# Two token mixers whose convolution work is laid out anew among the weight splits

### What does this kernel compute?

```python
def token_mixer(h, w_in, conv_a, conv_a_bias, ln_a_g, ln_a_b, w_a, conv_b, w_b, w_o):
    z = h @ w_in                                        # (256, 1024) @ (1024, 4608)
    a_val, a_gate, s_b, s_c, s_x, g_a, g_b = jnp.split(z, splits, axis=-1)
    a = a_val * jax.nn.sigmoid(a_gate)
    a = causal_dwconv(a, conv_a) + conv_a_bias          # 31 taps, 512 channels
    a = jax.nn.silu(layernorm(a, ln_a_g, ln_a_b))
    y_a = a @ w_a                                       # (256, 512) @ (512, 1024)
    u = causal_dwconv(s_c * s_x, conv_b)                # 3 taps, 512 channels
    y_b = (s_b * u) @ w_b                               # (256, 512) @ (512, 1024)
    merged = jax.nn.sigmoid(g_a) * y_a + jax.nn.sigmoid(g_b) * y_b
    return merged @ w_o                                 # (256, 1024) @ (1024, 1024)
```

### What does the change do?

- The 31-tap convolution's input is transposed between the two units of the third chunk (S_C) and not after the chunk; the banks are renamed to suit. The short convolution's input and its gate are transposed between the units of chunks S_B and G0.
- ScalarE's and VectorE's taps are dealt out in small counts between the splits; the `w_b` splits of ScalarE are queued before the LayerNorm.
- The short convolution accumulates in PSUM, in two groups of six taps after two different splits.
- GpSimd sums its two channel tiles and then makes three low splits (both of `w_b`, the second of `w_a`).
- The channel sums of the LayerNorm are pair-wise additions in place of reductions. The mean's matmul comes after the whole projection, the variance's inside the first unit of `w_b`. Normalising, SiLU and the split of its result go in two halves.

Cut to its core:

```diff
...
+        ACT_TAP_COUNTS = (5, 6, 5, 6, 6, 5, 6, 6, 5, 6, 6)
...
-        Z_BANKS = (0, 2, 4, 0, 2, 0, 2, 0, 2)
-        LN_BANK, CONV_BANK = 4, 5
+
+        Z_BANKS = (0, 2, 6, 0, 2, 0, 2, 0, 2)
+        SMALL_BANK, CONV_BANK = 4, 5
...
+                eng.wait_ge(tap_added, ACT_TAPS * (l + 1))
+                eng.tensor_tensor(pair_sum[:, :], conv_a[:, DVE_TILES, :], conv_a[:, DVE_TILES + 1, :],
+                                  ALU.add).then_inc(pair_sum_ready, 1)
+                for j in (U_WB, U_WB + 1, U_WA + 1):
+                    lo(Unit(LAYER_UNITS * l + j))
...
-                for j in range(8, 12):
+                hi(Unit(U + 7))
+                taps(ACT_TAP_COUNTS[0])
+                hi(Unit(U + 8))
+                from_z(l, S_C, ACT.Copy, lambda t: gates[:, t, 0:BANK], c_ready)
+                taps(ACT_TAP_COUNTS[1])
+                for j in range(9, 12):
                     hi(Unit(U + j))
-                    taps(TAPS_PER_UNIT)
-                from_z(l, S_B, ACT.Copy, lambda t: b_tok[:, t, :], b_ready)
+                    taps(ACT_TAP_COUNTS[j - 7])
...
-                for k in range(G0, NZ - 1):
-                    for j in range(2):
-                        hi(Unit(U + 2 * k + 2 + j))
-                        taps(TAPS_PER_UNIT)
+                hi(Unit(U + 12))
+                from_z(l, S_B, ACT.Copy, lambda t: b_tok[:, t, :], b_ready)
+                taps(ACT_TAP_COUNTS[5])
+                hi(Unit(U + 13))
+                taps(ACT_TAP_COUNTS[6])
+                for k in range(G0, NZ - 2):
                     at = (k - G0) * BANK
+                    hi(Unit(U + 2 * k + 4))
                     from_z(l, k, ACT.Sigmoid, lambda t: gates[:, t, at:at + BANK], gate_ready,
                            (v_ready, TT * (l + 1)) if k == G0 else (a_ready, TT * (l + 1)))
-                taps(ACT_TAPS)
+                    taps(ACT_TAP_COUNTS[2 * k - 3])
+                    hi(Unit(U + 2 * k + 5))
+                    taps(ACT_TAP_COUNTS[2 * k - 2])
+                assert made[0] == ACT_TAPS
+                hi(Unit(U + U_WB))
+                at2, at3 = 2 * BANK, 3 * BANK
+                from_z(l, NZ - 2, ACT.Sigmoid, lambda t: gates[:, t, at2:at2 + BANK], gate_ready)
+                hi(Unit(U + U_WB + 1))
 
                 eng.wait_ge(ub_ready, TT * (l + 1))
...
+                from_z(l, NZ - 1, ACT.Sigmoid, lambda t: gates[:, t, at3:at3 + BANK], gate_ready)
...
+                hi(Unit(U + U_WA))
                 eng.wait_ge(var_done, l + 1)
...
+                hi(Unit(U + U_WA + 1))
...
+                for half in range(2):
+                    eng.wait_ge(normed, 2 * l + half + 1)
...
+                    eng.wait_ge(lnsilu_ready, NC * l + 2 * half + 2)
+                    nc.scalar.activation(flat[:, BANK * half:BANK * (half + 1)], act[:, BANK * half:BANK * (half + 1)],
+                                         ACT.Copy).then_inc(branch_hi_ready[0], 1)
...
+
+                short = [(c, k) for pair in range(0, NC, 2) for k in range(KB) for c in (pair, pair + 1)]
...
+                        acc = ps[:, SMALL_BANK, SEQ * (c % 2):SEQ * (c % 2 + 1)]
...
+                            ins_ = nc.vector.tensor_scalar(acc, src, w, None, ALU.mult)
+                        else:
+                            ins_ = nc.vector.scalar_tensor_tensor(out=acc if k < KB - 1 else conv_b[:, c, :], in0=src,
+                                                                  scalar=w, in1=acc, op0=ALU.mult, op1=ALU.add)
...
-                for j in range(6, 9):
+                lo(Unit(U + 6))
+                conv_taps(4)
+                lo(Unit(U + 7))
+                conv_taps(4)
+                lo(Unit(U + 8))
+                conv_taps(5)
+                lo(Unit(U + 9))
+                conv_taps(2)
+                product(S_X, v_tok, gates[:, :, 0:BANK], c_ready, v_ready)
+                conv_taps(4)
+                for j in range(10, 13):
                     lo(Unit(U + j))
-                conv_taps(8)
-                lo(Unit(U + 9))
-                product(S_X, v_tok, gates[:, :, 0:BANK], c_ready, v_ready)
+                    conv_taps(6)
+                lo(Unit(U + 13))
+                conv_taps(3)
+                lo(Unit(U + 14))
+                short_taps(0, 6)
+                lo(Unit(U + 15))
+                short_taps(6, 12)
+                lo(Unit(U + 16))
...
-                for j in range(10, U_WB):
-                    lo(Unit(U + j))
-                    conv_taps(6 if j < 14 else 10)
...
-                conv_taps(len(taps))
...
-                eng.wait_ge(tap_added, ACT_TAPS * (l + 1))
-                nc.vector.tensor_reduce(ln_sum[:, :], conv_a[:, :, :].rearrange("p c n -> p n c"), AX.X,
-                                        ALU.add).then_inc(ln_sum_ready, 1)
-
-                eng.wait_ge(conv_b_dve, NC * KB * (l + 1))
+                lo(Unit(U + 17))
+
...
+                conv_taps(len(taps))
+
+                eng.wait_ge(conv_a_dve, DVE_TILES * KA * (l + 1))
+                done(nc.vector.tensor_tensor(ln_sum[:, :], conv_a[:, 0, :], conv_a[:, 1, :], ALU.add))
+                eng.wait_ge(pair_sum_ready, l + 1)
+                nc.vector.tensor_tensor(ln_sum[:, :], ln_sum[:, :], pair_sum[:, :], ALU.add).then_inc(ln_sum_ready, 1)
+
                 eng.wait_ge(ub_ready, TT * (l + 1))
                 eng.wait_ge(branch_hi_ready[1], l + 1)
                 nc.vector.tensor_tensor(branch_lo[1][:, :, :], conv_b[:, :, :], branch_hi[1][:, :, :],
...
+                eng.wait_ge(mean_done, l + 1)
+                nc.vector.tensor_tensor(conv_a[:, :, :], conv_a[:, :, :],
+                                        ps[:, SMALL_BANK:SMALL_BANK + 1, 0:SEQ].to_broadcast([P, NC, SEQ]),
+                                        ALU.subtract).then_inc(centred, 1)
...
-                nc.vector.tensor_reduce(ln_sum[:, :], a_tok[:, :, :].rearrange("p t (c n) -> p n t c", n=SEQ), AX.XY,
+                squares = a_tok[:, :, :].rearrange("p t n -> p (t n)")
+                done(nc.vector.tensor_tensor(squares[:, 0:BANK], squares[:, 0:BANK], squares[:, BANK:2 * BANK], ALU.add))
+                nc.vector.tensor_tensor(ln_sum[:, :], squares[:, 0:SEQ], squares[:, SEQ:2 * SEQ],
                                         ALU.add).then_inc(ln_sum_ready, 1)
-                lo(Unit(U + U_WB))
-                lo(Unit(U + U_WB + 1))
+                eng.wait_ge(unit_lo, U + U_WA)
+                lo(Unit(U + U_WA))
                 eng.wait_ge(ln_sd_ready, l + 1)
...
+                for half in range(2):
+                    part = conv_a[:, 2 * half:2 * half + 2, :]
+                    nc.vector.tensor_tensor(part, part,
+                                            ln_rstd[:, :].rearrange("p (a n) -> p a n", a=1).to_broadcast([P, 2, SEQ]),
+                                            ALU.mult).then_inc(normed, 1)
+                for half in range(2):
+                    eng.wait_ge(branch_hi_ready[0], 2 * l + half + 1)
...
+                        eng.wait_ge(unit_lo, U + U_WO)
                         lo(Unit(U + U_WO))
...
-            def channel_transposes(src, l, ready, done_sem):
...
+                def z(k, between=None):
                     for j in range(2):
+                        if j and between is not None:
+                            between()
                         up_unit(Unit(U + 2 * k + j), j, Z_BANKS[k], TT)
...
+                def v_transposes():
+
+                    channel_transposes(v_tok, 6, l, v_ready, vT_done)
+
+                def b_transposes():
+
+                    eng.wait_ge(convin_b_ready, TT * (l + 1))
+                    channel_transposes(b_tok, 6, l, b_ready, bT_done)
+
+                up_by_tile(U, 3 * l, 0)
+                z(A_GATE)
...
-                    eng.wait_ge(params_ready, 2)
-                channel_transposes(a_tok, l, a_ready, aT_done)
+                    params_transposes()
+                z(S_C, lambda: channel_transposes(a_tok, 0, l, a_ready, aT_done))
+                eng.wait_ge(convin_a_ready, TT * (l + 1))
                 z(S_X)
-                z(S_B)
-                eng.wait_ge(convin_a_ready, TT * (l + 1))
-                channel_transposes(v_tok, l, v_ready, vT_done)
-                z(G0)
-                eng.wait_ge(convin_b_ready, TT * (l + 1))
-                channel_transposes(b_tok, l, b_ready, bT_done)
+                z(S_B, v_transposes)
+                z(G0, b_transposes)
                 z(G0 + 1)
                 eng.wait_ge(gate_ready, 4 * l + 1)
                 z(G0 + 2)
                 eng.wait_ge(gate_ready, 4 * l + 2)
-                up_unit(Unit(U + 2 * NZ - 2), 0, Z_BANKS[NZ - 1], TT)
...
+                z(G0 + 3)
+
+                eng.wait_ge(conv_b_dve, KB * NC * (l + 1))
                 eng.wait_ge(ln_sum_ready, 2 * l + 1)
-                mm(ps[:, LN_BANK, 0:SEQ], mean_of[:, :], ln_sum[:, :], start=True, stop=True).then_inc(mean_done, 1)
```

(136 more changed lines are left out.)

### What did one profiled run look like?

How to read it: one execution, slowest core, us unless ns; L and a number is a source line. 1 busy time by engine, 2 the same in 40 slices (tenths; PEclk the granted TensorE clock), 3 DMA queues, 4 the chain that set the end, 5 groups by cost and what they waited for, 6 DMA issues and landing times.

```text
span 1578.5 us, 19865 instructions
## 1 busy us (share of the span) xinstructions
PE 1507.9 (96%) x6922; PEld 1242.9 (79%) x6922; DVE 1254.1 (79%) x1018; ACT 1004.3 (64%) x830; POOL 144.0 (9%) x158
## 2 busy tenths in 40 slices
PE   7979899999988889999999999999999999999996
PEld 5857688887866778888887887887888888888884
DVE  5688644446679778888889888889889888888886
ACT  4675344434685347767767777767767776776774
POOL 2690100001391000000000000000000000000000
PEclk9989999999998979999999999999999999999999
DMA  9534455554534449989999999999999998998992
GB/s 353 180 111 165 169 188 190 192 176 174 187 134 161 158 159 365 378 318 360 378 342 339 383 342 338 372 354 326 378 369 327 359 380 315 369 378 317 369 370 101
DMA packets 189416, 446.91 MB, mean 283 GB/s; under 512 B 7136, under 2 KB 9232, under 8 KB 189376
## 3 DMA queue, kind: packets, MB, share of 16 engines
q1 hardware_dynamic: 188448, 444.10, 78.6%
q0 software_dynamic: 928, 2.28, 0.4%
HBM read 445.30 MB, written 1.05 MB: 283 GB/s over the span
## 4 chain that ended last, share of the span: by engine, by line
PE 80%; DVE 11%; ACT 4%; issue 4%; DVEq 0%; DMA 0%; POOL 0%; SPq 0%; ACTq 0%
PE ps L1121 25%; PE ps L1123 25%; PE ps L1122 25%; DVE w_lo L715 4%; ACT w_hi L454 2%; PE ps L1364 2%; PE ps L1284 2%; DVE x L1028 1%; DVE conv_b L831 1%; DVE h L736 1%; ACT h L505 1%; DVE ps L802 0%; PE ps L1173 0%; DVE newton L730 0%; DMA gain<-in_l_norm 0%
## 5 line engine op out<-in xcount | busy, mean ns | idle before, releaser
L715 DVE TENSOR_TENSOR w_lo<-raw,w_hi 128x2048 fp32r<-128x2048 f32 x419 | 960.9, 2304 | 247.5 <-ACT w_hi L454 245.3
L454 ACT ACTIVATE w_hi<-raw 128x2048 fp32r<-128x2048 f32 x421 | 805.5, 1916 | 252.7 <-PE ps L1123 251.0
L1121 PE MATMUL ps<-w_hi,actT_hi 128*128 128x512 f32 (+1 forms) x1440 | 570.5, 396 | 34.8 <-DVE w_lo L715 29.9
L1123 PE MATMUL ps<-w_hi,actT_lo 128*128 128x512 f32 (+1 forms) x1440 | 561.9, 390 | 0.0
L1122 PE MATMUL ps<-w_lo,actT_hi 128*128 128x512 f32 (+1 forms) x1440 | 561.1, 390 | 0.0
L1121 PEld LDWEIGHTS ps<-w_hi,actT_hi 128*128 128x128 f32 x1440 | 272.8, 189 | 98.1 <-DVE w_lo L715 35.6
L1123 PEld LDWEIGHTS ps<-w_hi,actT_lo 128*128 128x128 f32 x1440 | 272.6, 189 | 57.0
L1122 PEld LDWEIGHTS ps<-w_lo,actT_hi 128*128 128x128 f32 x1440 | 273.2, 190 | 53.2
L1121 PE MATMUL ps<-w_hi,branch_hi 128*128 128x512 f32 x600 | 235.9, 393 | 3.6 <-DVE w_lo L715 2.2
L1122 PE MATMUL ps<-w_lo,branch_hi 128*128 128x512 f32 x600 | 234.0, 390 | 0.0
L1123 PE MATMUL ps<-w_hi,branch_lo 128*128 128x512 f32 x600 | 233.8, 390 | 0.0
(11 more groups left out here) (145 smaller groups left out, 532.2 us busy)
## 6 DMA issues: line engine op xcount, KB each, us to landing
raw<-in_l_moe_w SPq DMA_DIRECT2D x336, 1024.0 KB, 7.1
raw<-in_l_w_in SPq DMA_DIRECT2D x36, 1024.0 KB, 4.9
raw<-in_l_ffn_w SPq DMA_DIRECT2D x33, 1024.0 KB, 5.1
raw<-in_l_w_o SPq DMA_DIRECT2D x8, 1024.0 KB, 4.9
raw<-in_l_w_b SPq DMA_DIRECT2D x4, 1024.0 KB, 5.0
raw<-in_l_w_a SPq DMA_DIRECT2D x4, 1024.0 KB, 4.8
gain<-in_l_norm POOLq DMA_DIRECT2D x3, 512.0 KB, 4.7
x<-in_x SPq DMA_DIRECT2D x2, 512.0 KB, 5.7
```

Of the source, the lines that this page charges most:

```text
L454: nc.scalar.activation(w_hi[u.split][:, :], raw[u.raw][:, :], ACT.Copy).then_inc(unit_hi, 1)
L715: nc.vector.tensor_tensor(w_lo[u.split][:, :], raw[u.raw][:, :], w_hi[u.split][:, :], ALU.subtract).then_inc(unit_lo, 1)
L1121: mm(dst, act_hi, wh, start=start, stop=False)
L1123: return mm(dst, act_lo, wh, start=False, stop=stop)
```

### How fast was the old version?

| what | value |
|---|---|
| time, median of 3 runs | 1577.82 us (1577.73 to 1582.57) |
| the profiled execution's own time | 1580.37 us |
| its span | 1578.5 us |
| PE (TensorE) busy | 1507.9 us, 96% |
| DVE (VectorE) busy | 1254.1 us, 79% |
| ACT (ScalarE) busy | 1004.3 us, 64% |
| POOL (GpSimd) busy | 144.0 us, 9% |
| shares of the chain that ended last | PE 80%, DVE 11%, ACT 4%, issue 4% |
| mean granted TensorE clock | 0.984 of full speed |

### Did it help?

About level: a run takes 0.23% less time than it did.

The kernel after took 1575.19 us (median of 13 runs, 1573.66 to 1575.87) against 1577.89 us before (median of 13): a ratio of 0.9977 over all runs, 95% interval 0.9969 to 0.9985 (the medians alone give 0.9983). It is faster, but by 2.7 us where 15 us were forecast. The profiled executions have spans of 1573.5 and 1578.5 us, 5.0 us apart; the execution of the kernel before that was profiled took 1580.37 us, 2.5 us above its median (the kernel after: 1575.36 us, 0.2 above), so the spans show 2.3 us too much.

What follows compares the result with a forecast made beforehand. TensorE was taken to be bound by weight splits standing in VectorE's queue behind conv taps. Saving 13 us less 5.5 us of new waits gives 7.5 us a mixer, 15 us for two: 1563 us, range 1552 to 1573.

Steps and rivals of the forecast that it cites:

- The gain in the projection: In each mixer, TensorE's waiting for split weights falls by about 11 us and its slow clock by 2 us.
- The short conv's taps in PSUM: Accumulating taps of the short conv take 0.48 us in PSUM instead of 0.94, some 4 us less.
- The engines' work of some 60 us each: In the mixer, VectorE's, ScalarE's and GpSimd's work should now just fit beside twelve units of TensorE.
- The 5.5 us of new waits: Per mixer: about 3 us for the variance, 1 to 2 us for mean and GpSimd's first split, a little in chunks.
- The strongest way to a slower end: VectorE's splits stretch GpSimd's adds and splits by half; w_b and w_a wait, 17 us a mixer: 1586 us; slower 0.06.
- The sum of 15 us: Over both mixers: 13 us saved less 5.5 us of new waits, 7.5 us a mixer, giving 1563 us.

### Why was the prediction wrong?

The main cause of the small gain: GpSimd's three splits held up VectorE's additions and low parts between the projection and `w_a`, each until the GpSimd instruction was over, and TensorE waited for VectorE. The instructions held are those that read both inputs from SBUF, as GpSimd does: an addition took 4.67 us in place of 0.42. With the three splits on VectorE and all else as changed, the kernel took 1555.39 us, where the change as made took 1575.19 us (each beside a kernel before of 1579.89 and 1577.89 us). So having the splits on GpSimd took back about 20 us of a gain of 22 to 25 us.

- The gain in the projection, forecast at 13 us a mixer (11 us of waiting, 2 us of slow clock): right. TensorE's 10.3 us wait disappeared and it ran busy at full clock until 118 us. With the splits on VectorE, `w_b` of the first mixer began at 119.97 us against 133.92 before, 14 us earlier.
- The short conv's taps in PSUM, forecast at 0.48 us for 0.94: the number is right, 0.47 us. Why they had taken 0.94 stays open: they read both inputs from SBUF beside GpSimd's adds, so this may have been the same holding, and no run has them without GpSimd. The engines' work of some 60 us each beside twelve units did fit.
- The 5.5 us of new waits a mixer (3 us for the variance, 1 to 2 us for the mean and GpSimd's first split, a little in the chunks): this is the step that failed. It priced GpSimd's splits by their own length (5.04 us, as long as a unit) and VectorE's instructions at their undisturbed lengths. GpSimd's splits took 4.50 to 4.75 us and were nearly in time (the first was ready 0.5 us after the point at which `w_b` began with all splits on VectorE), and for the variance TensorE did not wait at all. But the second channel sum took 4.67 us in place of 0.42, the low part of `w_b`'s input 5.54 in place of 1.22, and TensorE waited 2.4 and then 4.2 us. Behind that it ran ten products at the lower clock, nine of them at 0.43 us in place of 0.23, 2 us in all, and at `w_a` it waited 2.1 us for the third held instruction. That is 10.7 us, of the 13 or 14 won. With the three splits on VectorE the same places cost 1.0 and 0.7 us, at full clock.
- The strongest way to a slower end named contention but the wrong victim: it had GpSimd stretched by VectorE. Here the long GpSimd instruction came first, and the short VectorE instruction on the critical path stood. With one operand of two of these instructions moved to PSUM the kernel took 1566.02 us; with GpSimd's splits cut into four it took 1563.11 us. Both leave GpSimd the same bytes, and the second leaves VectorE its own too, so what costs is the holding, not the bytes.
- The sum of 15 us became 6.45 us at the end of the second mixer, 5.0 us in the spans and 2.7 us in the medians. Of the difference, 2.3 us are the profiled execution of the kernel before, which was slower than its median. Another 1.4 us of the lead were lost behind the second mixer, most of it in the expert layer: 6.5 us at its first selection (558.0 against 564.5 us), 5.3 us at its last (1339.5 against 1344.8 us). What cost them is not shown.

The page before and its trace held the sign of it. GpSimd's adds of one size took 722 ns at least and 2814 ns at most; a long one met VectorE's split of 2.3 us, which has two SBUF inputs too. And the one split that GpSimd already had, the one of 5.04 us by which its splits were priced, had held a VectorE instruction of a single column: 1.18 us, where the next of the same kind took 0.22, and it ended with the split, at 189.0 us.

```profile
L441 POOL TENSOR_TENSOR conv_a<-conv_a,h x120: 722/738/2814, 58.4 to 480.2; 128x256 f32<-128x256 f32 x120
...
93.79 4.17 POOL L441 TENSOR_TENSOR conv_a<-conv_a,h 128x256 f32<-128x256 f32 x3
94.47 2.90 DVE L715 TENSOR_TENSOR w_lo<-raw,w_hi 128x2048 fp32r<-128x2048 f32 x1 [3.06 <-ACT w_hi L454]
...
183.96 5.04 POOL L421 TENSOR_TENSOR w_lo<-raw,w_hi 128x2048 fp32r<-128x2048 f32 x1 [67.81 <-ACT w_hi L454]
187.83 1.18 DVE L730 SCALAR_TENSOR_TENSOR newton<-rstd,sumsq 128x1 f32<-128x1 f32 x1
...
189.24 0.22 DVE L730 SCALAR_TENSOR_TENSOR newton<-rstd,sumsq 128x1 f32<-128x1 f32 x1
```

Such a spread in a group of equal instructions says that something outside the engine may hold it, and the mean of 1000 ns hides it. I took it for GpSimd's speed.

### What carries over to other kernels?

Work handed to GpSimd to relieve VectorE was free here only while VectorE had no instruction with two SBUF inputs to do: taps with one input in PSUM took 478 ns beside GpSimd's adds, but beside a GpSimd split of 4.75 us an addition of 0.42 us on the critical path took 4.67. Before moving work, list VectorE's instructions of that stretch by their operands. Then put one input in PSUM (1566.02 us here), keep GpSimd's instructions short (1563.11 us), or leave the work on VectorE (1555.39 us), which does the same split in 2.28 us. When equal instructions on neighbouring rows differ about tenfold in length, look at what the other engine started just before, and where the longer one ends.

### What did the runs show that I had not expected?

The holding passes on. When two VectorE instructions were freed by an operand in PSUM, the next two with both inputs in SBUF were caught by the same GpSimd splits (4.31 us for 0.69, 5.68 us for 1.29). And the price is not only the wait: the hole of 8 us sent TensorE to the lower clock level (0.50 of full speed from 125 to 130 us), and behind the wait of 3.3 us with GpSimd's splits cut into four the granted clock was 0.75 from 120 to 125 us. With holes of 1 to 2 us, splits on VectorE, it stayed at 1.00 there. GpSimd needs 4.50 to 4.75 us for a split that VectorE does in 2.28 us. The Trainium skill, page "GPSIMD Engine Reference", section "3.1 Elementwise — side-by-side cycle accounting", gives 4497 and 2293 ns for an addition of two float32 tiles of this size; the traces agree, with 4.50 us at best.
